# A hybrid encoder on one core: one more feed-forward group in seven-product form, with the down products regrouped

## The edit

One group per feed-forward goes from plain to fast: PLAIN is 2, FAST is 9. The nine are three pairs and a `last_three` of three groups in a row, whose down products follow together over all eight banks (LAST_DOWN_BANKS). Both plain groups' down products are done together in front, in `down_two`; there is no single one any more, so x gets five sets of additions in place of six (DOWNS). The last three products of a group accumulate in PSUM onto the banks of the earlier ones (ADDED, `onto`): c5_copy on ScalarE and v_sum and gate_lo on VectorE vanish, and silu_low, the low sigmoid and c22 read PSUM. With that, product 0 of a group waits for the silu_low of the group before it (was: for c11_read), and product 6 for c22. On VectorE and ScalarE the front of a feed-forward is written in a new order; SyncE has a second place for down rows with a semaphore of its own, and loads the last group's down rows three items before the end; GpSimd does the first fast group's edges after item 3 in place of item 8, and in feed-forward 1 among the decay and bias transfers.

The core of the diff (lines that only rename, and the functions that moved out of `pair` with the same body, are left out):

```diff
-PLAIN = 3
+PLAIN = 2
...
-PAIRS = FAST // 2
+PAIRS = FAST // 2 - 1
 DOWNS = 2 + PAIRS
...
+PAIR_ITEM, PAIR_TILE = 3 * PLAIN, 4 * PLAIN + 8
...
+OP_ORDER = (S1, S3, N2, A11, S4, A12, A22)
 PRODUCTS = ((0, A11), (1, S1), (3, S3), (2, N2), (0, A12), (3, A22), (1, S4))
+ADDED = 4
...
+        PAIR_BANKS, LAST_DOWN_BANKS = AB + PB[2:4] + AB[0:2], PB[0:2] + AB + PB[2:4]
...
+                def next_group(first, q):
+                    for piece, which, half in ((1, 0, 0), (2, 1, 0), (5, 0, 1), (6, 1, 1)):
+                        after(first + piece)
+                        gate_up(l, f, which, half, q)
...
+                for p in range(PAIRS + 1):
                     I, q = PAIR_ITEM + ITEMS_PAIR * p, PLAIN + 2 * p
                     after(I - 1)
+                    down_rows(l, f, q)
                     if p == 0:
                         sp.wait_ge(op_lo_ready, 7 * (2 * l + f) + 7)
-                    down_rows(l, f, q)
-                    down_rows(l, f, q + 1, down_second)
+                    down_rows(l, f, q + 1, 1)
+                    next_group(I, q + 1)
+                    next_group(I + PROD, q + 2)
+                after(FFN_ITEMS - 3)
+                down_rows(l, f, GROUPS - 1)
...
+                elif F4:
+                    pool.wait_ge(weights_lo, ffn_item(l, f) + LO_CREDIT + 4)
...
+            decays(0, 7)
+            edges(0, 0, 0)
+            decays(7, DEPTH * RET_HEADS)
+            nearest(0, 2)
+            edges(0, 0, 1)
+            nearest(2, DIL_HPG)
...
+                def down_two(item):
...
+                    first = lambda m: down_part(2, 1, m, PAIR_BANKS[m], True, False)
                     for m in range(4):
-                        bank_free(e, m)
                         first(m)
+                    pe.wait_ge(up_scaled, 2 * c0 + 6)
...
                     split_done(item + 1)
-                    pe.wait_ge(hid_lo, 2 * (g0 + q) + 4)
+                    pe.wait_ge(hid_lo, 2 * g0 + 4)
...
+                def group(F, item, slots, bank3_free, bank2_free):
+                    free = ((silu_lo_ready, F + FREE), (c12_done, F + FREE), bank3_free, bank2_free,
+                            (c1_copied, F + 1), (u3_done, F + 1), (c22_done, F + 1))
+                    for j, (bank, op) in enumerate(PRODUCTS):
+                        pe.wait_ge(*free[j])
+                        product(item + j, slots[j], PB[bank], op, j >= ADDED)
...
+                def last_three():
+                    I, F, added = PAIR_ITEM + ITEMS_PAIR * PAIRS, FAST * F4 + 2 * PAIRS, DOWNS * F4 + 1 + PAIRS
+                    slots = [j % RING for j in range(3 * PROD)]
+                    group(F, I, slots[:PROD], (ffn_x, 8 * added + 6), (ffn_x, 8 * added + 5))
+                    for g in (1, 2):
+                        group(F + g, I + PROD * g, slots[PROD * g:PROD * (g + 1)], (c21_done, F + g + FREE), (u2_done, F + g + FREE))
...
+                    split_done(D)
+                    pe.wait_ge(hid_lo, 2 * q + 2)
+                    pe.wait_ge(ffn_x, 8 * added + 8)
+                    for m in (2, 3, 4, 5):
+                        down_part(4, 0, m, banks[m], True, False)
+                    for m, free in ((6, u2_done), (7, c21_done), (0, silu_lo_ready), (1, c12_done)):
+                        pe.wait_ge(free, F + 3 + FREE)
+                        down_part(4, 0, m, banks[m], True, False)
+                    split_done(D + 1)
+                    pe.wait_ge(hid_lo, 2 * q + 4)
+                    for m in range(KT):
+                        last = down_part(0, 1, m, banks[m], False, False)
+                    last.then_inc(tiles_done, 1)
+                    split_done(D + 2)
+                    pe.wait_ge(hid_lo, 2 * q + 6)
+                    for m in range(KT):
+                        down_part(2, 2, m, banks[m], False, True).then_inc(tiles_done, 1)
...
-                split_done(4)
-                pe.wait_ge(hid_lo, 2 * g0 + 2)
-                for m in range(KT):
-                    bank_free(0, m)
-                    down_part(2, 1, m, AB[m % 4], True, True).then_inc(tiles_done, 1)
-                gate(5, 4, 2)
-                split_done(6)
-                up(0, 2, 0)
-                up(0, 2, 1)
-                down_two(7, 1, 1, 2)
+                down_two(4)
...
+                operands(0, 3)
+                down_hi(1, 4, 6)
                 hidden_his(1)
-                down_hi(1, 2, 16)
-                sigmoids(2)
-                down_hi(2, 4, 18)
...
+                group_hi(0, 0, 0, 8)
+                group_hi(0, 0, 1, 8)
+                operands(3, 7)
...
+                def sums(F, tile):
+                    done(T0 + tile + 3)
+                    dve.wait_ge(c1_copied, F + 1)
+                    dve.tensor_tensor(u2, c1, PB[2][:, :], ALU.add).then_inc(u2_done, 1)
+                    dve.wait_ge(u2_done, F + 1 + FREE)
+                    dve.tensor_tensor(u3, u2, PB[3][:, :], ALU.add).then_inc(u3_done, 1)
+                    dve.wait_ge(u3_done, F + 1)
+                    dve.tensor_tensor(c22, u3, PB[1][:, :], ALU.add).then_inc(c22_done, 1)
...
+                def silu_low(F):
+                    dve.wait_ge(sig_lo_ready, F + 1)
+                    dve.tensor_tensor(silu_lo, PB[0][:, :], silu_lo, ALU.mult).then_inc(silu_lo_ready, 1)
...
+                def chain(i, g):
+
+                    B, F, q = PAIR_TILE + TILES_PAIR * i + PROD * g, FAST * F4 + 2 * i + g, g0 + PLAIN + 2 * i + g
+                    piece_lo(i, g + 1, 0)
+                    piece_lo(i, g + 1, 1)
+                    sums(F, B)
+                    piece_lo(i, g + 1, 2)
+                    t2(F + 1)
+                    silu_low(F)
+                    gate_hi(F, B)
+                    piece_lo(i, g + 1, 3)
+                    up_lo(F, B)
+                    hidden_hi(F, q)
+                    t4(F + 1, q + 1)
+                    hidden_lo(F)
+                    piece_lo(i, g + 1, 4)
+                    y_low(q, g, 0)
+                    piece_lo(i, g + 1, 5)
+                    y_low(q, g, 1)
+                    piece_lo(i, g + 1, 6)
...
+                def last_three():
+                    i = PAIRS
+                    B, I, F = PAIR_TILE + TILES_PAIR * i, PAIR_ITEM + ITEMS_PAIR * i, FAST * F4 + 2 * i
+                    for j in (2, 3, 4, 5, 6):
+                        piece_lo(i, 0, j)
+                    chain(i, 0)
+                    chain(i, 1)
+                    sums(F + 2, B + 2 * PROD)
+                    lo(I + 3 * PROD, 4, 2048, raw[:, 2, :])
+                    lo(I + 3 * PROD + 1, 0, 2048, down_second)
+                    end_chain(i, 2)
+                    lo(I + 3 * PROD + 2, 2, 2048, raw[:, 2, :])
...
                 lo(4, 2, 2048, raw[:, 2, :])
                 gates(1, 4)
-                lo(5, 4, 2048, raw[:, 0, :])
+                F, q = FAST * F4, g0 + PLAIN
                 dve.wait_ge(xn_ready, 8 * (F4 + 1))
                 dve.tensor_tensor(s_acc, xn21, xn22, ALU.add).then_inc(s_ready, 1)
                 dve.wait_ge(s_ready, 4 * F4 + 1)
                 dve.tensor_tensor(xn21, xn11, xn21, ALU.subtract).then_inc(s_ready, 1)
                 operand_lo(0, S1)
                 dve.tensor_tensor(s_acc, xn11, s_acc, ALU.subtract).then_inc(s_ready, 1)
-                add_down(0, 8, 0)
                 operand_lo(1, S3)
-                add_down(0, 8, 1)
+                ups(1, 6)
+                lo(5, 4, 2048, raw[:, 2, :])
                 dve.wait_ge(s_ready, 4 * F4 + 3)
                 operand_lo(2, N2)
-                add_down(0, 8, 2)
                 dve.tensor_tensor(s_acc, xn12, s_acc, ALU.add).then_inc(s_ready, 1)
-                add_down(0, 8, 3)
-                lo(6, 0, 2048, raw[:, 1, :])
-                for m in range(4, 6):
-                    add_down(0, 8, m)
+                piece_lo(0, 0, 0)
+                piece_lo(0, 0, 1)
+                operand_lo(3, A11)
+                add_down(0, 8, 0, PAIR_BANKS)
+                add_down(0, 8, 1, PAIR_BANKS)
                 dve.wait_ge(s_ready, 4 * F4 + 4)
-                operand_lo(3, S4)
-                for m in range(6, KT):
-                    add_down(0, 8, m)
-                ups(1, 6)
-                lo(7, 2, 2048, raw[:, 2, :])
-                gates(2, 16)
-                lo(8, 4, 2048, raw[:, 2, :])
-                ups(2, 18)
-                operand_lo(4, A11)
-                for m in range(4):
-                    add_down(1, 20, m, PLAIN_BANKS)
+                operand_lo(4, S4)
                 operand_lo(5, A12)
                 operand_lo(6, A22)
-                add_down(1, 20, 4, PLAIN_BANKS)
-                piece_lo(0, 0, 0)
-                piece_lo(0, 0, 1)
-                add_down(1, 20, 5, PLAIN_BANKS)
-                add_down(1, 20, 6, PLAIN_BANKS)
-                t2(0, 0)
-                add_down(1, 20, 7, PLAIN_BANKS)
-                t4(0, 0)
-                with dve.Fori(0, PAIRS - 1) as i:
```

(31 more changed lines are left out.)

417 lines of the change are left out of this document (174 added, 243 removed).

## The program it belongs to

```python
D_MODEL, SEQ, DEPTH, D_FF = 1024, 512, 2, 2816      # one batch, float32
def swiglu(h, w_gate, w_up, w_down):
    return (jax.nn.silu(h @ w_gate) * (h @ w_up)) @ w_down
for l in range(DEPTH):
    x = x + 0.5 * swiglu(rmsnorm(x, norm_ffn1[l]), ffn1_gate[l], ffn1_up[l], ffn1_down[l])
    ...
    x = x + merged @ w_out[l]
    x = x + 0.5 * swiglu(rmsnorm(x, norm_ffn2[l]), ffn2_gate[l], ffn2_up[l], ffn2_down[l])
```

## The kernel as it stood

| | |
|---|---|
| time, median of 3 runs | 2634.09 us (2633.91 to 2637.86) |
| the profiled execution | 2634.64 us |
| its span, first to last instruction | 2632.8 us |
| TensorE busy | 2619.0 us (99%), 14658 matmuls |
| VectorE busy | 1881.9 us (71%) |
| ScalarE, GpSimd busy | 1097.5 us (42%), 239.9 us (9%) |
| DMA | 269.70 MB, mean 102 GB/s |
| granted TensorE clock, mean | 1.000 |

### Its profile

How to read it: one execution, slowest core, us unless ns; L and a number is a source line. 1 busy time by engine, 2 the same in 40 slices (tenths; PEclk the granted TensorE clock), 3 DMA queues, 4 the chain that set the end, 5 groups by cost and what they waited for, 6 DMA issues and landing times.

```text
span 2632.8 us, 38540 instructions
## 1 busy us (share of the span) xinstructions
PE 2619.0 (99%) x14658; PEld 2306.5 (88%) x14658; DVE 1881.9 (71%) x2462; ACT 1097.5 (42%) x1561; POOL 239.9 (9%) x143
## 2 busy tenths in 40 slices
PE   8999999999999999999999999999999999999999
PEld 6899998888888888999988999888888888889998
DVE  8788865564665467888878888664755644689887
ACT  5343444454543233443433434444544522333333
POOL 2512100000000000211001111000000000001110
PEclk9999999999999999999999999999999999999999
DMA  7433233233224333333223332432322333324331
GB/s 239 124 104 96 80 128 101 81 93 95 83 66 144 100 106 99 111 113 104 88 81 112 96 104 71 153 92 64 115 82 80 100 116 98 115 80 137 96 96 56
DMA packets 293325, 269.70 MB, mean 102 GB/s; under 512 B 14036, under 2 KB 272513, under 8 KB 292685
## 3 DMA queue, kind: packets, MB, share of 16 engines
q1 hardware_dynamic: 288072, 259.09, 31.8%
q0 software_dynamic: 4512, 5.04, 0.7%
q10 hardware_dynamic: 646, 4.31, 0.4%
HBM read 259.75 MB, written 13.28 MB: 104 GB/s over the span
## 4 chain that ended last, share of the span: by engine, by line
PE 89%; DVE 5%; issue 2%; ACT 2%; DMA 1%; POOL 0%; SPq 0%; DVEq 0%; ACTq 0%; POOLq 0%
PE proj L574 22%; PE proj L576 22%; PE proj L575 22%; PE acc L574 6%; PE acc L575 6%; PE acc L576 6%; DVE ring_lo L1566 1%; ACT ring_hi L1111 1%; PE acc L844 1%; DVE xs L1592 1%; DVE work L1733 1%; DMA raw<-in_ffn_down 1%; PE acc L783 0%; DVE y_lo L1596 0%; DVE work L1580 0%
## 5 line engine op out<-in xcount | busy, mean ns | idle before, releaser
L574 PE MATMUL proj<-h_hi,ring_hi 128*128 128x512 f32 (+1 forms) x1664 | 572.1, 344 | 0.9 <-DVE work L1620 0.8
L576 PE MATMUL proj<-h_hi,ring_lo 128*128 128x512 f32 (+1 forms) x1664 | 567.2, 341 | 0.0
L575 PE MATMUL proj<-h_lo,ring_hi 128*128 128x512 f32 (+1 forms) x1664 | 566.8, 341 | 0.0
L574 PE MATMUL proj<-y_hi,ring_hi 128*128 128x256 f32 (+1 forms) x1376 | 427.1, 310 | 0.0
L576 PE MATMUL proj<-y_hi,ring_lo 128*128 128x256 f32 (+1 forms) x1376 | 426.8, 310 | 0.0
L575 PE MATMUL proj<-y_lo,ring_hi 128*128 128x256 f32 (+1 forms) x1376 | 426.7, 310 | 0.0
L574 PEld LDWEIGHTS proj<-h_hi,ring_hi 128*128 128x128 f32 x1664 | 316.1, 190 | 37.2 <-issue 1.7
L1111 ACT ACTIVATE ring_hi<-raw 128x1024 fp32r<-128x1024 f32 (+1 forms) x175 | 223.9, 1281 | 299.1 <-PE acc L576 210.5
L576 PEld LDWEIGHTS proj<-h_hi,ring_lo 128*128 128x128 f32 x1664 | 315.8, 190 | 35.7
L575 PEld LDWEIGHTS proj<-h_lo,ring_hi 128*128 128x128 f32 x1664 | 316.2, 190 | 33.7
L1566 DVE TENSOR_TENSOR ring_lo<-raw,ring_hi 128x1024 fp32r<-128x1024 f32 (+1 forms) x176 | 296.6, 1688 | 48.7 <-ACT ring_hi L1111 48.2
(11 more groups left out here) (276 smaller groups left out, 3876.3 us busy)
## 6 DMA issues: line engine op xcount, KB each, us to landing
raw<-in_ffn_gate SPq DMA_DIRECT2D x88, 512.0 KB, 3.9
raw<-in_ffn_up SPq DMA_DIRECT2D x88, 512.0 KB, 4.2
raw<-in_w_in SPq DMA_DIRECT2D x136, 256.0 KB, 3.6
raw<-in_w_in SPq DMA_DIRECT2D x60, 512.0 KB, 4.7
raw<-in_ffn_down SPq DMA_DIRECT2D x56, 512.0 KB, 4.4
work<-in_ffn_down SPq DMA_DIRECT2D x32, 512.0 KB, 6.1
raw<-in_w_out SPq DMA_DIRECT2D x16, 512.0 KB, 4.1
raw<-in_w_ret_o SPq DMA_DIRECT2D x12, 512.0 KB, 3.8
```

Source lines behind the costliest of these rows:

```text
L574: pe.matmul(o, s_hi, m_hi, start=start, stop=False)
L575: pe.matmul(o, s_hi, m_lo, start=False, stop=False)
L576: return pe.matmul(o, s_lo, m_hi, start=False, stop=stop)
```

## Timing with the edit

Run time stayed within half a per cent, up by 0.39%.

The changed kernel takes 2644.58 us (median; 2634.09 before). The ratio of the runs is 1.0039, 95% interval 1.0029 to 1.005: slower by some 10 us, where 2641 was predicted, in the range of 2626 to 2647. One of the seven runs took 5372.81 us and is left out of the ratio; the other six lie between 2643.47 and 2648.8. The profiled execution took 2644.19 us, 9.6 us more than before's in span.

The account below looks back on a forecast made before the run. TensorE, busy 99% of the span, was taken as the bound: 2634.64 - 6.4 - 3.0 + 3.9 + 3.9 + 2.1 + 7.2 = 2642.3, brought to 2641 us for the median and overlapping waits; range 2626 to 2647.

Parts of the forecast that it names:

- The matmuls: In each feed-forward one group goes from 96 matmuls of 512 columns to 168 of 256: 6.4 us less in all.
- the old waits: TensorE's earlier waits, three on y_lo at down products and two on work at seven-product groups: 3.0 us, all gone.
- The last three groups: Third group's product 0 waits for silu_low, behind GpSimd's second edge: 1.8 us lost, four times, 7.2; bounds 1.3 and 2.6.
- The front of feed-forwards 2 to 4: GpSimd's two edges delay VectorE's lo(4) and L1574, so lo(5) comes 1.3 us late each, 3.9 in all; bounds 0 and 2.
- The front of feed-forward 1: Second down rows land late behind the decay_full expansion; TensorE waits for lo(5) and loses 3.9 us; bounds 2 and 6.
- So they land between 64.7 and 67: Feed-forward 1's second down rows, issued at 52.41, with a median 12.3 us to landing among the decay transfers.
- if the front's wait is on something else: Sign against the forecast: TensorE's front wait is not on the second down rows' split (about 4 us in feed-forward 1).
- The first pair: First group's product 5 waits for u3, VectorE being later: 0.5 us a feed-forward, 2.1 in all; bounds 0 and 4.3.
- That cover is thin but stays: Between a pair's first and second group, silu_low ends 1.1 us before need, so no wait there.
- Rival C: Clock falls after feed-forward 1's front wait of 6 us, slowing matmuls by 1.3 us: near 2644.5; chance 0.10.
- Rival A: Covers hold in front and last three, up half reaching GpSimd 2.8 us after issue, not 4.6: about 2626.5; chance 0.17.
- The sum: Profiled run's 2634.64 plus all terms gives 2642.3; lower median and slight overlap of waits bring it to 2641.

Follow-up runs that it names:

- the first three edits: Each against the changed kernel: silu_low ahead of piece 2 in the middle group, 2643.11 us; GpSimd's edges later, 2656.14; second operand behind lo(5), 2649.56.

## Review

### Why the prediction was right, point by point

**The matmuls**, -6.4, and the old waits, -3.0: as predicted. The pitch is unchanged except behind long waits, and with the new waits nearly removed 5.5 us (medians) to 6.7 us (profiled runs) of the 9.4 come out.

**The last three groups** were predicted at 1.8 each, 7.2; measured 1.8, 2.4, 2.3, 1.9, 8.4. The mechanism and each step are there: the issue comes 30.8 us after the stage's start (1262.70; the stage begins two groups of 20.155 before 1272.17). The term that was too small is the 4.6 us from issue to GpSimd: 4.7, 5.3, 5.5 and 4.8 in the four, and the losses follow it. What the prediction did not see is that c12 stands in the same queue: silu_low alone ahead saves 2.4 of the 8.4.

**The front of feed-forwards 2 to 4**: 1.3 each predicted, 1.0 to 1.2 measured, by the two collisions that the prediction named. The Trainium skill, page "SBUF — State Buffer", section "SBUF: two separate sides", says that one of the two engines holds the shared ports for a whole instruction and the other blocks; the rows agree (3.36 for 2.29, and 4.34 for GpSimd's 2.40).

**The front of feed-forward 1**: 3.9 predicted, 3.6 measured, but for another reason in this trace, and so the number is near by luck. The step that failed is "So they land between 64.7 and 67": the rows had landed by 64.40, and VectorE was late by GpSimd's edges, as in the others. The prediction also counted one wait, at lo(5), and not the one for ups' bank after 24 matmuls, where 2.1 of the 3.6 were lost; by its own sign ("if the front's wait is on something else") it is wrong here. The mechanism that it named is real all the same: in the six experiments that keep the decay transfers ahead the rows came at 65.9 to 68.2, and in five of them TensorE lost 4.6 to 5.6 us at lo(5) behind the landing. Both causes stood side by side, and which one shows depends on a microsecond or two; with one trace for each kernel it is not known how often either does. That the decay transfers slow the landing is shown by moving them: 4.0 us.

**The first pair**: 2.1 predicted at u3 of its first group (four times 0.5 is 2.0); 1.6 measured, none of it there: the nearness of the sum is luck. "That cover is thin but stays", said of silu_low between the first and second group, failed in feed-forward 3 (0.46). The other 1.1 us is in feed-forward 1's second group, where GpSimd's next edge, held up by the issue of the bias transfers until 110.74, meets VectorE: with those moved it starts at 105.56 and the 1.1 us are gone.

**Rival C** came true in another place: the clock fell to half not after feed-forward 1's front but after one of the last three's waits (1.2 us); that the time is the rival's 2644.5 is chance. In six of the experiments it came true in its own place. The prediction's argument against it, a granted clock of 1.00 in the slow matmuls of the earlier trace rows, was a misreading of the view: the trace has no record of the clock ahead of 14.93 us, the profile counts time without a record as full, and in each of the twelve traces the slow first matmuls end within 0.4 us of the first record. They start 0.43 us apart, as the later ones do where the record says 0.50. **Rival A** was decided the way the prediction named: the half came 5.3 us after its issue, not 2.8.

**The sum** for the profiled run was 2642.3; it took 2644.2. More than predicted: 1.2 in the last three, 1.5 at half clock, 1.0 at the second matmuls behind waits; less: 0.9 in front and 0.5 at the first pair. What was taken off for overlap between waits, some 0.7, was not there.

### What to carry to other kernels

When an engine waits for another that has no gap, taking the wait away at one place moves it to the next: the first three edits here each removed the wait they were aimed at (the two in front not in feed-forward 1, where the landing stood behind it), and the kernel went from 1.5 us faster to 11.5 us slower than the changed one; only sets of such edits, which follow the queue to where it has slack again, gave the time back. Before a gain of a few microseconds in matmuls is counted, write down for each operation that the matmul engine newly waits for what stands ahead of it in its queue, down to the transfer. A wait found in the trace is a candidate for reordering when the waited-for engine itself stands idle (4.55 us here), and a sign of backlog when it does not.

### What the runs showed of the hardware that was not expected

The granted clock fell to 0.50 (1.2 GHz) after waits of about 2 us in the middle of a stretch in which TensorE was otherwise full: in the profiles of seven kernels after 5 of 23 waits of 1.6 to 2.9 us in the last three groups (those of 1.9, 1.9, 1.9, 2.3 and 2.4; the longest, 2.9, was not among them), for 13 to 15 matmuls of 256 columns (1.2 to 1.4 us), once only 1.6 us after the wait's end. Behind waits of 2.5 to 5.6 us in feed-forward 1 the pitch of 512 columns was 0.43 for 7 to 11 matmuls, six times out of six. The Trainium skill, page "TensorE: Matmul & The Clock Gate", section "Part 1: The HAM clock gate", lists two states of the clock, 1.2 and 2.4 GHz, and the rows show these two.

The transfers that expand decay_full (448 KB each) lengthened the time to landing of feed-forward 1's second down rows two- to threefold: medians of 9.8 to 12.7 us in the eight profiles in which they are issued ahead of them, 4.0 to 4.2 in the four in which they come behind.
